# A gather ring of seven places, later eleven, instead of six and ten, with half the scratch for dynamic transfers

## The chip, the cores and the metric

One core of one Trainium2 chip runs the whole program. The metric is the device time of one launch in microseconds (us), the median of several runs.

## The reference

One encoder block over 512 tokens of width 1024. Everything is float32. Cut to what matters here:

```python
h = rms_norm(x, norm_mix_g)
x = x + token_mixers(h, mem, ...)      # HGRN2 scan, short convolution, attention to 256 memory tokens,
                                       # three gated branches, one output projection
h = rms_norm(x, norm_ffn_g)
x = x + peer(h, w_q, sub_keys, u, v)
y = rms_norm(x, final_norm_g)

def peer(h, ...):                      # 8 heads, product keys 128 x 128 -> 16384 experts
    q = (h @ w_q).reshape(T, 8, 2, 128)
    s = einsum('thpd,hpkd->thpk', q, sub_keys)
    top_s, top_i = top_k(s, 16)                    # per half key
    best_s, best_pos = top_k(all pair sums, 16)    # per head
    gate = softmax(best_s)
    # per token: 8 x 16 = 128 experts, a row of u and a row of v each
    act = gelu(einsum('td,thkd->thk', h, u[idx]))
    return einsum('thk,thkd->td', gate * act, v[idx])
```

For every token 128 rows of 1024 numbers of `u` and as many of `v` are fetched by an index that the program has computed. That is the bulk of the traffic.

## The kernel before, in words

The 512 tokens lie in four tiles of 128, one token to a partition; two tiles make a half. The token mixers run over whole halves, the expert part over single tiles.

**The gather.** `u` and `v` stand side by side in one table `uv`, so one expert is a row of 2048 numbers, 8 KB. A gather fetches one expert for each of a tile's 128 tokens, 1 MB, with one indirect transfer from GpSimd (line 510). There are 128 gathers to a tile, 512 in all, numbered g = 0 to 511 in one order that all engines keep. Each lands in a place of a ring. For each gather VectorE takes the dot product of the row's first half with the token's `h2` (line 987, in `dots`), ScalarE takes the Gelu of it (line 770) and multiplies it into a diagonal matrix that already holds the gate (lines 764 and 773), and TensorE multiplies that diagonal with the row's second half in two products of 512 columns and adds them in PSUM, in the tensor `wide` (line 542, `products`). The last of these counts up the semaphore `used`; with it the place is free.

**The ring.** For g below 256 a gather sits in place g modulo `RING`, and GpSimd waits in `wait_free` until gather g - `RING` is used. From g = 256 on (`WIDE_FROM`) four further places are added, which are hT (two of them), oT and mem_kv, tensors of the mixers that are dead by then; gathers 256 to 259 wait for the mixers' last readers, and the order of the places is the tuple `SECOND`. From there gather g waits until gather g - `WIDER` is used. `diag` and `acts` have `WIDER` places. The ring itself is the beginning of `arena`, whose later parts are h2, x2 and the small tensors of the top-k; the scan's tensors overlay the same arena earlier on.

**The order.** `plan()` writes one list of steps for all engines. The mixers of half 0, the output projection, the first queries and keys come first. With the first indices, at 507 us of the profile, the gathers begin, and `spread` lays them between the remaining steps, two to four at a time: first between queries, keys and top-k of tile 0 (gathers 0 to 61, nine to a group of eight heads' worth), then between the convolution of half 1 and the top-k of tile 1 (to 123), then the attention, the gates and branches, output projection and queries of half 1 (to 255), the queries and top-k of tile 2 (to 325), the top-k of tile 3 (to 383), and last gathers alone (384 to 511). "best" (lines 1170 to 1192) and "look" (1206 to 1222) are VectorE's parts of a top-k. VectorE, ScalarE and TensorE each work through the list in order, TensorE with a small swap that puts a projection ahead of the gathers in front of it (`tensor_order`). A gather also waits for its indices, `idx_done`, one count for each 16 gathers. Weights come from SyncE's queue into a ring of four blocks, each loaded when the block four before has been used (line 468).

**The scratch.** `dynamic_dma_scratch_size` is the number of bytes of each SBUF partition that are set aside for the descriptors of transfers that GpSimd issues.

Of the kernel before, what the change touches and what calls it, by code (L numbers as in the profile page):

```python
# [39 lines left out]
NK = 128  # L40
TOP = 16
SLOTS = PH * TOP
RING = 6
WIDER = 10
WIDE_FROM = 256
SECOND = (6, 7, 8, 9, 4, 5, 0, 1, 2, 3)
QH = 8
HQ = PH // QH

# [36 lines left out]
def plan():  # L86
# [71 lines left out]
    def gather(n):  # L158

        nonlocal slot  # L160
        while n > 0:
            t, k = divmod(slot, SLOTS)
            m = min(n, SLOTS - k)
            steps.append(("gather", t, k, m))
            slot, n = slot + m, n - m

            if pending and [s[0] for s in steps if s[0] not in ("gather", "drain", "open", "last", "store")][-1] != "query":
                steps.extend(pending.pop(0))
            if k + m == SLOTS:
                steps.append(("drain", t))  # L170
                if t + 1 < NT:
                    steps.append(("open", t + 1))
                    pending.extend([[], [("last", t)], [("store", t)]])
                else:
                    steps.extend([("last", t), ("store", t)])
# [26 lines left out]
    while slot < NT * SLOTS:  # L202
        gather(RING if pending else SLOTS - slot % SLOTS)
    return steps


def tensor_order(steps):
# [5 lines left out]
    while i < len(steps) - 1:  # L213
        a, b = steps[i:i + 2]
        if a[0] == "gather" and a[3] <= RING and (chunks_of(b) or b[0] in ("logits", "turn_p", "values")):
            steps[i:i + 2] = b, a
# [5 lines left out]
def chunks_of(step):  # L222

    k = step[0]
    if k in ("norm_in", "norm_mem"):
        return [("B" if k == "norm_in" else "A", step)]
    if k == "kv":
        return [("A", (*step, c)) for c in range(2)]
    if k in ("z", "q"):
        return [("A", (*step, c)) for c in range(2)]  # L230
    if k == "v":
        return [("A", (*step, t)) for t in range(NT)]
    if k == "conv":
        return [("A" if step[4] == "C" else "B", step)]
    if k in ("mq", "query"):
        return [("A", step)]
    if k == "branch":
        return [("A", (*step, "gate")), ("B", (*step, "br"))]
    if k == "hg":
        return [("A", (*step, "z")), ("A", (*step, "ss"))]  # L240
    if k == "wout":
        return [("B", step)]
    if k in ("turn", "keys"):
        return [("A", (*step, g)) for g in range(2)]
    return []
# [29 lines left out]
def build(nc, a, out):  # L275
# [19 lines left out]
    with ExitStack() as ctx:  # L295
        def sb(name, shape, dt=F32):
            return ctx.enter_context(nc.sbuf_tensor(name, shape, dt))

        def sem(name):
            return ctx.enter_context(nc.semaphore(name))  # L300
# [32 lines left out]
        tiny = sb("tiny", [P, 32])  # L333
        acts = sb("acts", [P, 3, WIDER])
        diag = sb("diag", [P, WIDER, P])

        junk = qpT[:, :, :].rearrange("p c t -> p (c t)").bitcast(BF16)

        AR = RING * 2 * D + NT * D + TPH * D + 3 * HP * TOP + 2 * PH * NCAND + 3 * SLOTS + TOP * NCAND + 2 * NT * SLOTS
        arena = sb("arena", [P, AR])  # L340
        at = [0]

        def cut(n):
            at[0] += n
            assert at[0] <= AR, at[0]
            return arena[:, at[0] - n:at[0]]
# [14 lines left out]
        at[0] = 0  # L361
        ring = cut(RING * 2 * D).rearrange("p (s n) -> p s n", s=RING)
        h2 = cut(NT * D).rearrange("p (t n) -> p t n", t=NT)
# [38 lines left out]
        gd_done, ge_done, idx_done, gate_done = sem("gd_done"), sem("ge_done"), sem("idx_done"), sem("gate_done")  # L402
        landed = [sem(f"landed{i}") for i in range(WIDER)]
        dot, gel, wgt, dia, used = sem("dot"), sem("gel"), sem("wgt"), sem("dia"), sem("used")
# [10 lines left out]
        def n_of(r, key):  # L415
            return place[r][key] + 1
# [17 lines left out]

        rows_at = [ring[:, i, :] for i in range(RING)]
        rows_at += [hT[:, 4 * i:4 * i + 4, :].rearrange("p k t -> p (k t)") for i in range(2)]
        rows_at += [oT[:, :, :].rearrange("p h t -> p (h t)"), mem_kv[:, :]]

        def spot(g):
            return g % RING if g < WIDE_FROM else SECOND[(g - WIDE_FROM) % WIDER]  # L440

# [3 lines left out]
        def wait_free(engine, g):  # L445
# [3 lines left out]
            elif g < WIDE_FROM:  # L449
                engine.wait_ge(used, 1 + g - RING + 1)  # L450
            elif g < WIDE_FROM + WIDER - RING:
                engine.wait_ge(A_full, n_of("A", ("branch", 1, BRANCH_ORDER[-1], 3, 1, "gate")))
                engine.wait_ge(y0_done, H * HALVES)
                engine.wait_ge(pv_made, H * HALVES)
            elif g < WIDE_FROM + WIDER:
                engine.wait_ge(used, 1 + g - (WIDER - RING) - RING + 1)
# [818 lines left out]
```

## Time and profile before

| | us |
|---|---|
| median of 3 runs | 2032.81 (2032.6 to 2034.97) |
| the profiled execution | 2032.27 |
| span of the profiled execution | 2030.5 |
| TensorE matmul busy | 1782.9 |
| VectorE busy | 1099.1 |
| ScalarE busy | 815.0 |
| GpSimd busy | 563.7 |
| mean granted TensorE clock | 0.965 |

The span runs from the first instruction to the last, the profiled execution's own time is 1.8 us more. Busy times overlap, since the engines work side by side. The profile has a chain of waits as well: it is followed back from the last instruction, at each step to what released it, and so it says whose duration counted at which moment.

### The profile page before, as it was taken

What the parts mean: (1) busy time and instruction counts of PE and PEld (TensorE: products, weight loads), DVE (VectorE), ACT (ScalarE), POOL (GpSimd) and SP (SyncE); (2) the same over time, 40 slices, a digit from 0 to 9 for tenths busy, and PEclk for the clock granted to TensorE, in tenths of its full rate; (3) what the DMA queues carried; (4) which work ended last, traced back from release to release, by engine and by line L of the source; (5) the groups of instructions that cost most, each with busy time, mean ns of one, the idle gap of its engine ahead of it and who ended that gap; (6) DMA issues with size and microseconds to landing.
All of it is one profiled execution on the core that took longest, in us unless ns stands there. A gap on an engine that the chain in (4) does not pass through costs nothing.

```text
span 2030.5 us, 18965 instructions
## 1 busy us (share of the span) xinstructions
PE 1782.9 (88%) x5776; PEld 1063.3 (52%) x5776; DVE 1099.1 (54%) x2941; ACT 815.0 (40%) x2080; POOL 563.7 (28%) x516
## 2 busy tenths in 40 slices
PE   7999898999888889888899999988998779877776
PEld 5558887887545344444466666554554233322222
DVE  2004634113775788864643434467778997544444
ACT  2113225102443444345655554335445444433333
POOL 0000000000333433333333222343444445433331
PEclk8999999999899999998999999999999889999999
DMA  5322222253999999987999999999999999999996
GB/s 210 117 78 86 91 73 94 104 196 125 368 380 366 383 393 400 419 332 281 402 360 355 367 355 402 374 393 406 420 409 377 398 386 405 421 421 421 420 421 287
DMA packets 92949, 644.60 MB, mean 317 GB/s; under 512 B 10288, under 2 KB 11440, under 8 KB 16944
## 3 DMA queue, kind: packets, MB, share of 16 engines
q0 software_dynamic: 73728, 536.90, 65.8%
q1 hardware_dynamic: 18544, 104.39, 13.6%
q10 hardware_dynamic: 576, 2.10, 0.3%
q8 instruction: 46, 0.75, 0.1%
q14 instruction: 55, 0.45, 0.1%
HBM read 641.26 MB, written 2.10 MB: 317 GB/s over the span
## 4 chain that ended last, share of the span: by engine, by line
PE 55%; DMA 18%; DVE 17%; ACT 5%; issue 3%; POOL 0%; DVEq 0%; ACTq 0%; SPq 0%; POOLq 0%
PE bank L533 30%; PE wide L542 21%; DMA arena<-in_uv,arena 18%; DVE arena L987 4%; DVE arena L1173 2%; DVE arena L1170 2%; DVE arena L1192 1%; ACT diag L773 1%; PE wide L641 1%; DVE ys L1177 1%; DVE hT L987 1%; PE bank L555 1%; DVE arena L1215 1%; DVE arena L1217 1%; PE bank L657 1%
## 5 line engine op out<-in xcount | busy, mean ns | idle before, releaser
L542 PE MATMUL wide<-arena,diag 128*128 128x512 f32 x1632 | 781.3, 624 | 150.7 <-ACT diag L773 150.4
L510 POOL DMA_INDIRECT arena<-in_uv,arena x408 | 447.7, 1097 | 1264.9 <-PE wide L542 710.6
L987 DVE CUSTOM_DVE_ANT_0 arena<-arena 128x1024 f32<-128x1024 f32 x408 | 487.9, 1222 | 231.8 <-DMA arena<-in_uv,arena 230.8
L542 PEld LDWEIGHTS wide<-arena,diag 128*128 128x128 f32 x1632 | 310.9, 198 | 566.8 <-issue 301.5
L533 PE MATMUL bank<-hT,W 128*128 128x256 f32 (+2 forms) x1600 | 405.4, 409 | 6.9 <-ACT ys L864 4.5
L533 PEld LDWEIGHTS bank<-hT,W 128*128 128x128 f32 x1600 | 307.1, 193 | 109.4 <-issue 73.8
L770 ACT ACTIVATE acts<-acts 128x1 f32<-128x1 f32 x512 | 102.6, 200 | 584.6 <-DVE acts L987 584.2
L773 ACT ACTIVATE diag<-diag,acts 128x128 f32<-128x128 f32 x512 | 205.7, 402 | 49.0 <-ACT acts L770 2.2
L764 ACT ACTIVATE diag<-cst,arena 128x128 f32<-128x128 f32 x512 | 198.1, 387 | 0.1
L542 PE MATMUL wide<-hT,diag 128*128 128x512 f32 x208 | 105.9, 647 | 27.7 <-ACT diag L773 27.7
L533 PE MATMUL bank<-mx,W 128*128 128x256 f32 x512 | 115.2, 379 | 0.7 <-ACT mx L923 0.7
L533 PEld LDWEIGHTS bank<-mx,W 128*128 128x128 f32 x512 | 97.1, 190 | 25.2 <-issue 13.4
L1131 DVE TENSOR_TENSOR gsb<-gsb,bank 128x256 f32<-128x256 f32 x32 | 13.5, 421 | 153.1 <-PE bank L533 153.1
L510 POOL DMA_INDIRECT hT<-in_uv,arena x52 | 63.9, 1229 | 96.6 <-PE wide L542 87.5
L533 PE MATMUL bank<-ys,W 128*128 128x256 f32 x384 | 90.7, 379 | 0.0
L770 ACT ACT_TABLE_LOAD x68 | 87.2, 1283 | 1.2
L542 PEld LDWEIGHTS wide<-hT,diag 128*128 128x128 f32 x208 | 40.2, 204 | 88.4 <-ACT diag L773 52.4
L533 PEld LDWEIGHTS bank<-ys,W 128*128 128x128 f32 x384 | 73.0, 190 | 9.9
L987 DVE CUSTOM_DVE_ANT_0 hT<-hT,arena 128x1024 f32<-128x1024 f32 x52 | 62.4, 1221 | 28.2 <-DMA hT<-in_uv,arena 28.2
L902 ACT ACTIVATE gsb<-bank 128x256 f32<-128x256 f32 x48 | 18.3, 383 | 141.7 <-PE bank L533 141.5
L1036 DVE TENSOR_TENSOR_SCAN arena<-arena 128x512 f32<-128x512 f32 x4 | 4.9, 1224 | 129.6 <-ACT arena L825 116.0
L542 PE MATMUL wide<-oT,diag 128*128 128x512 f32 x104 | 51.8, 621 | 9.1 <-ACT diag L773 9.1
(165 smaller groups left out, 1469.2 us busy)
## 6 DMA issues: line engine op xcount, KB each, us to landing
W<-in_w_in SPq DMA_DIRECT2D x52, 1024.0 KB, 4.9
W<-in_w_pq SPq DMA_DIRECT2D x16, 1024.0 KB, 7.2
W<-in_w_br SPq DMA_DIRECT2D x24, 512.0 KB, 5.8
W<-in_w_out SPq DMA_DIRECT2D x8, 1024.0 KB, 8.5
arena<-in_uv,arena POOLq DMA_INDIRECT x408, 9.9
W<-in_w_kv SPq DMA_DIRECT2D x4, 1024.0 KB, 13.4
hT<-in_xT SPq DMA_DIRECT2D x4, 512.0 KB, 9.4
arena<-in_x SPq DMA_DIRECT2D x4, 512.0 KB, 6.8
```

The source lines that it names most:

```text
L510: pool.indirect_dma_start(rows_at[spot(g)], None, a["uv"], bass.IndirectOffsetOnAxis(ap=idx[:, t, k:k + 1], axis=0))\
L533: last = mm(outp, lhs(k), rhs(k), start=(k == 0), stop=(k == kc - 1))
L542: last = mm(wide[:, 512 * c:512 * c + 512], diag[:, s, :], rows_at[s][:, D + 512 * c:D + 512 * c + 512], start=False, stop=False, skip_gro ...
L555: last = mm(bank[:, 0:n], ones, sq[:, k, :], start=(k == 0), stop=(k == KD - 1))
L641: last = mm(wide[:, n * P:n * P + P], kdn[d][:, n // 2, n % 2, :], v[:, n // 2, h * P:h * P + P], start=True, stop=True)
L657: last = mm(tp[:, cc], state[d][:, n, :], cumG[d][:, cc], start=False, stop=(d, n) == work[-1], skip_group_check=True)
L764: af(diag[:, spot(g), :], ident, ACT.Copy, scale=gate[:, t, k:k + 1]).then_inc(wgt, 1)
L770: af(acts[:, 1, s:s + 1], acts[:, 0, s:s + 1], ACT.Gelu).then_inc(gel, 1)
L773: af(diag[:, s, :], diag[:, s, :], ACT.Copy, scale=acts[:, 1, s:s + 1]).then_inc(dia, 1)
L987: ve.tensor_tensor_reduce(rows_at[s][:, 0:D], rows_at[s][:, 0:D], h2[:, t, :], 1.0, 0.0, ALU.mult, ALU.add, acts[:, 0, s:s + 1]).then_inc( ...
L1170: tick(ve.max(value[:, i, o_:o_ + 8], source(i)))
L1173: tick(ve.max_index(where[:, i, o_:o_ + 8], value[:, i, o_:o_ + 8], source(i)))
```

## The change

The ring has 7 places of its own and 11 with the four added ones, `SECOND` names the eleven in their new order, and the scratch for dynamic transfers has 4096 bytes of a partition where it had 8192. `arena`, `diag` and `acts` follow from the constants: `arena` is 2048 numbers of a partition (8 KB) longer, `diag` 128 and `acts` 3. Nothing else differs.

```diff
-RING = 6
-WIDER = 10
+RING = 7
+WIDER = 11
 WIDE_FROM = 256
-SECOND = (6, 7, 8, 9, 4, 5, 0, 1, 2, 3)
+SECOND = (7, 8, 9, 10, 4, 5, 6, 0, 1, 2, 3)
...
-    nc = _bacc.Bacc("TRN2", target_bir_lowering=False, num_devices=1, dynamic_dma_scratch_size=8192)
+    nc = _bacc.Bacc("TRN2", target_bir_lowering=False, num_devices=1, dynamic_dma_scratch_size=4096)
```

In `wait_free` the constants mean that gather g waits for gather g - 7 (below 256) or g - 11 (from 260 on) to be used, where it waited for g - 6 or g - 10. In `plan`, `gather(RING if pending else ...)` makes the steps of gathers just after 384 seven long where they were six, so "last" and "store" of tile 2 come after gather 397 and 404 in place of 395 and 401.

## Rows read from the trace of the kernel before

**Rows 1.** The page's head and its busy times of each engine.

```profile
span 2030.5 us, 18965 instructions
...
PE 1782.9 (88%) x5776; PEld 1063.3 (52%) x5776; DVE 1099.1 (54%) x2941; ACT 815.0 (40%) x2080; POOL 563.7 (28%) x516
```

**Rows 2.** Stretches: length, busy of PE, PEld, DVE, ACT, POOL, clock, DMA share, GB/s.

```profile
506.00:700.00 194.00, 164.43 (x473) 90.19 (x473) 137.68 (x459) 81.58 (x229) 72.49 (x65) 0.92 0.95 374
700.00:870.00 170.00, 150.97 (x426) 80.30 (x424) 144.40 (x480) 72.84 (x201) 65.97 (x59) 0.97 0.99 400
...
1040.00:1310.00 270.00, 266.39 (x953) 180.01 (x951) 105.57 (x194) 134.04 (x288) 81.83 (x72) 1.00 0.95 372
...
1440.00:1707.00 267.00, 222.98 (x560) 108.08 (x560) 230.42 (x785) 128.96 (x354) 116.61 (x101) 0.93 0.98 396
...
1745.00:2006.00 261.00, 205.42 (x416) 70.22 (x415) 127.63 (x207) 92.41 (x309) 96.73 (x101) 1.00 1.01 421
```

**Rows 3.** Chain of waits from 506 to 870 us, shares by line.

```profile
by line: DMA arena<-in_uv,arena 32.4%; PE wide L542 25.8%; PE bank L533 9.5%; issue 6.7%; DVE arena L987 5.4%; DVE arena L1173 4.1%; DVE arena L1170 3.0%; DVE arena L1192 2.3%; DVE ys L1177 1.4%; ACT diag L773 1.4%; POOL arena L510 1.2%; DV
```

**Rows 4.** The same from 870 to 1707 us, and its one DMA piece (start, length).

```profile
by line: PE wide L542 34.9%; PE bank L533 28.1%; DVE arena L987 6.2%; DVE arena L1173 3.7%; DVE arena L1170 2.9%; issue 2.7%; DVE arena L1192 2.1%; DVE hT L987 1.5%; DVE ys L1177 1.3%; DVE arena L1215 1.1%; DVE arena L1217 1.1%; DMA arena<-
...
956.22 8.68 DMA arena<-in_uv,arena
```

**Rows 5.** Waits from 506 to 870 us, of VectorE and of TensorE: total, times, longest.

```profile
DVE arena L987 <- DMA arena<-in_uv,arena: 66.5, 45, 5.6
...
PE wide L542 <- ACT diag L773: 48.4, 28, 5.3
```

**Rows 6.** Pieces of the chain from 506 to 870 us: start, length.

```profile
562.25 9.98 DMA arena<-in_uv,arena
617.95 10.93 DMA arena<-in_uv,arena
...
849.83 13.49 DMA arena<-in_uv,arena
```

**Rows 7.** GpSimd's instructions in order of time: start, length, idle before and its releaser.

```profile
609.35 0.98 POOL L510 DMA_INDIRECT arena<-in_uv,arena  x1 [0.75 <-PE wide L542]
611.07 0.94 POOL L510 DMA_INDIRECT arena<-in_uv,arena  x1 [0.74 <-PE wide L542]
616.24 1.40 POOL L510 DMA_INDIRECT arena<-in_uv,arena  x1 [4.23 <-PE wide L542]
617.95 0.94 POOL L510 DMA_INDIRECT arena<-in_uv,arena  x1 [0.32 <-PE wide L542]
```

**Rows 8.** Stretches as in rows 2, from one landing waited for to another.

```profile
512.00:572.00 60.00, 52.66 (x154) 30.01 (x155) 41.51 (x134) 26.93 (x75) 20.53 (x19) 0.89 0.97 386
572.00:629.00 57.00, 50.60 (x156) 29.07 (x155) 40.37 (x133) 23.64 (x68) 20.83 (x19) 0.94 0.96 375
...
747.00:782.00 35.00, 31.22 (x94) 16.90 (x92) 29.65 (x88) 16.30 (x43) 12.01 (x13) 1.00 1.01 420
...
809.00:863.00 54.00, 44.67 (x118) 22.78 (x117) 47.44 (x174) 21.45 (x60) 20.46 (x18) 0.93 1.01 420
```

**Rows 9.** Transfers from 1745 to 2000 us: packets, and us from issue to landing.

```profile
DMA packets 14800, 107.29 MB, mean 421 GB/s; under 512 B 1643, under 2 KB 1643, under 8 KB 1771
...
arena<-in_uv,arena POOLq DMA_INDIRECT x61, 20.6
```

**Rows 10.** VectorE's waits from 1440 to 1707 us: total, times, longest.

```profile
DVE arena L1170 <- ACT ys L936: 19.3, 4, 5.2
...
DVE arena L987 <- DMA arena<-in_uv,arena: 1.2, 1, 1.2
```

**Rows 11.** DMA queues of the whole run: packets, MB, share of 16 engines.

```profile
q0 software_dynamic: 73728, 536.90, 65.8%
```

**Rows 12.** SyncE's queue, what its weight loads waited for: total, times, longest.

```profile
SPq L468 <- PE bank L533: 1266.3, 72, 82.6
```

## The prediction

> **What bounds the kernel now.** The page comes first. Its busy line shows TensorE at 88% and everything else far below [rows 1], which looks like a kernel bound by TensorE. A share over the whole span can't say so, so I cut the span at the places where the list of steps changes its kind and read the stretches [rows 2]: in each the reader should compare the length with the busiest engine, and the last column with the highest value it reaches, 421 GB/s. Four kinds of stretch come out.
>
> - 506 to 870 us, gathers between top-k, queries and convolution: TensorE works 164 of 194 and 151 of 170 us, the transfers run at 374 and 400 GB/s, and a third of the chain is a gather in flight [rows 3].
> - 870 to 1310: mostly TensorE's. It works 266 of 270 us in the gate and branch part [rows 2].
> - 1310 to 1707: VectorE's top-k and TensorE's queries in turn. VectorE is busy 230 of 267 us after 1440 and waits for a landing 1.2 us in all [rows 2, 10]. Over 870 to 1707 the chain has transfers only at its tail, one piece of 8.68 us standing out [rows 4].
> - 1707 to the end: gathers alone. The transfers run at 421 GB/s throughout, a gather lands 20.6 us after its issue [rows 9], and 261 us pass at that rate [rows 2].
>
> One gather is 536.9 MB / 512 = 1.049 MB [rows 11], so at 421 GB/s it takes 2.49 us. This is the price of one place later on.
>
> **What one more place does.** Today's gather g is issued as soon as g - 6 is used. With seven places it waits for g - 7, and g - 7 being used is what releases today's gather g - 1. So with the consumers held fixed, every gather is issued when its predecessor is issued today. In rows 7 the gather of 617.95 would go out at 616.24, and the one of 616.24 at 611.07: the pauses of GpSimd (4.23 us there) move behind one more gather. The same holds with 11 for 10. Whether an earlier issue gives an earlier landing depends on the transfers' rate just then: where it is 420 already, only the queue gets longer.
>
> *506 to 870 us.* The chain has eleven gathers in flight here. The first has no place to wait for, ten are issued by a place becoming free (the first, the second and the last of the ten are in [rows 6]). I bound the gain twice.
>
> From above: what the transfers could have moved more. Eight stretches between 512 and 863 us, from landing to landing, of which rows 8 has four, run at 386, 375, 370, 365, 387, 420, 380 and 420 GB/s over 60, 57, 55, 23, 40, 35, 27 and 54 us. The missing part, (421 - rate) / 421 x length, is 5.0, 6.2, 6.7, 3.1, 3.2, 0.1, 2.6 and 0.1: 27 us. TensorE's waits of 48.4 us and VectorE's waits for landings of 66.5 us in this stretch [rows 5] are larger, so they don't cap it.
>
> From below: each of the ten pieces begins when its gather is issued, and the gather ahead was issued 1.7, 1.7, 1.3, 1.9, 1.8, 1.7, 1.7, 1.4, 2.3 and 1.9 us earlier (617.95 - 616.24 = 1.71 in rows 7 is the second). Three of the ten, with 5.9 us of the 17.4, end in the stretches at 420 GB/s, where nothing can be filled. 11.5 us are left, without counting that the gathers queued ahead of them land earlier too.
>
> I take 14 us, nearer to the lower bound: the rate can't come to 421 in every stretch, since the consumers still stop and start around each top-k with only one gather more of cover. What is late next is TensorE: from 572 to 629 us it is busy 50.6 of 57 us, VectorE 40.4 [rows 8], so both have the room for 4 to 6 us there.
>
> *870 to 1310.* The piece of 8.68 us at 956 [rows 4] starts when the gather before it freed a place; TensorE has products of its own until just before it, so 1 us of it goes. The rest hangs on TensorE and moves forward as a block: what was gained stays, nothing is added.
>
> *1310 to 1707, now with 11 places.* VectorE waits for a landing 1.2 us [rows 10]. An earlier landing is worth nothing, the block moves forward.
>
> *1707 to the end.* Transfers never stop. The finish is where the count of landed gathers stands when this stretch starts, plus the rest at 2.49 us. In the stretch before, the transfers wait for places (396 GB/s, 25 of 421 missing over 267 us = 16 us [rows 2]), so they are always as far ahead of the consumers as the ring allows, and a ring of one more is one gather further: 2.5 us. This is the surest term. The move of "last" by two gathers costs nothing, because eight gathers are in flight (20.6 / 2.49) while VectorE is away.
>
> *What it adds.* No instruction. Scratch and `diag` change addresses alone. SyncE's weight loads share the transfers; they are issued long ahead, for their queue waits 1266 us for TensorE to finish with a block [rows 12] and no wait of TensorE for weights stands among the longest ones. Cost nil, and if that cover were gone, one gather more in the queue, 2.5 us for a load that comes too late.
>
> Sum: 14 + 1 + 0 + 2.5 = 17.5 us off the profiled 2032.27 gives 2014.8. The median of the runs is 0.5 above the profiled execution: 2015.3.
>
> **The Trainium skill against this sum.** The stretch at 421 GB/s is 261 us long [rows 2]. "DMA: Bandwidth & Descriptors", section Specifications, puts the HBM limit of one core at about 358 GB/s. By that rule 374 and 400 GB/s would leave nothing to fill, and the change would be worth nothing before 1707 us; as an estimate it would stay near 2032, which is rivals 1 and 4. By that rule, the trace disagrees: 421 is measured.
> Each gather shows as 73728 / 512 = 144 packets, 9 on each of 16 engines [rows 11]. The same page, section The descriptor swizzle, counts nine read and nine write descriptors per engine for a 1 MiB transfer, and its section Terms gives 16 bytes to one. By it, 4096 bytes hold 256, or 28 gathers, an estimate from that page; by that rule the halved scratch never binds eleven. No row here shows the scratch.
>
> **The rivals.**
> 1. *Only the tail.* The transfers in 506 to 870 us are limited by something other than places: the rates below 421 would be the transfers' own when weights and gathers share them. For it: the share of busy transfer engines there is 0.95 and 0.99 [rows 2], so the engines were seldom empty even at 374. Against it: with weights among them 420 was reached twice [rows 8]. Gain 2.5 + up to 4: 2028 to 2030, say 2029.
> 2. *All of it.* Seven places saturate the stretch: 27 + 3 + 2.5 = 32.5 us, 2000.
> 3. *The scratch binds: slower.* GpSimd must find room in it before it can write a gather's descriptors. 8192 bytes carried eight gathers in flight [rows 9]; half of that is proven for four. If four were the limit, the early ring would act as one of four. A step from six to seven is priced at 14 us, so two steps down are at least 28, and in the top-k stretches after 1310 the lead that covers VectorE's absence shrinks as well: about 2065. It decides as soon as GpSimd's issues are late for something other than TensorE. Against it: six in flight at most gave 420 GB/s already [rows 8], so a limit of six or more costs little.
> 4. *No change beyond the tail because the change doesn't act*, the indices being what gathers wait for: GpSimd's waits before its issues name TensorE's line 542 [rows 7], so this is unlikely; 2030.
>
> **How the numbers follow.** My forecast, a gain of 8 to 26 us, gets 0.66; own range 2007 to 2025. Rival 1 gets 0.14, rival 2 0.08, rival 3 0.06, rival 4 0.03, the remaining 0.03 is slower in ways not named. The time is that of the forecast, 2015. The range has to hold rival 1's 2029 and most of the way to rival 2: 2003 to 2029.5. This kernel's runs tell 0.2%, 4 us, from no change. Faster by more than that: the forecast, rival 2 and a third of rival 1, 0.79. Within: the rest of rival 1, rival 4 and a little of the others, 0.13. Slower: 0.08.
>
> **What would show it.** The stretch from the first gather to the end of tile 1's top-k, 364 us now, should be about 14 shorter, at 385 to 395 GB/s in its first half and above 405 in its second, with VectorE's waits for landings down from 66.5 to near 50. From there to 1707 all should move as one, the same length within 2 us. The last stretch should start one gather further. In the tail, issue to landing should be 2.5 us longer, 23 us. If the first stretch is as long as it was, rival 1 is right; if GpSimd's issues get idle time that is not TensorE's, or the tail runs under 421, it is rival 3. The forecast is wrong if the block between 870 and 1707 gives back what the first stretch gained.

## The result and the profile after

The changed kernel takes 1998.53 us, the median of 4 runs (1995.08 to 2003.59), the kernel before beside it 2032.70. The ratio is 0.9839 with a 95% interval of 0.9818 to 0.9860: by the ratio 33 us faster, 1.6%. The direction is as forecast, the size is nearly double, and the time lies below the range that began at 2003. The profiled execution spans 1996.0 us where it spanned 2030.5.

The head of the page after, to be held against [rows 1]:

```profile
span 1996.0 us, 18965 instructions
...
PE 1774.7 (89%) x5776; PEld 1062.5 (53%) x5776; DVE 1096.8 (55%) x2941; ACT 814.4 (41%) x2080; POOL 574.1 (29%) x516
```

The same instructions, the same busy times within 11 us. What went is mostly waiting. Below are the stretches of the changed kernel, with the columns of [rows 2]. From 845 us on they are cut at the same points of the list of steps as [rows 2] from 870 on. The cut at 700 is at the same time in both, and there the changed kernel is further along:

```profile
506.00:700.00 194.00, 172.50 (x525) 97.15 (x523) 153.25 (x515) 87.00 (x249) 79.76 (x72) 0.97 1.00 415
700.00:845.00 145.00, 131.12 (x368) 70.47 (x369) 128.37 (x423) 67.22 (x183) 62.41 (x52) 0.96 1.00 415
...
1014.00:1284.00 270.00, 266.65 (x954) 180.22 (x952) 104.69 (x194) 134.07 (x287) 81.52 (x72) 1.00 0.95 371
1414.00:1682.00 268.00, 225.59 (x560) 109.29 (x560) 231.23 (x787) 129.37 (x355) 120.12 (x101) 0.92 0.98 399
...
1720.00:1972.00 252.00, 201.61 (x407) 69.10 (x408) 125.42 (x203) 91.34 (x305) 93.21 (x98) 1.00 1.01 427
```

Two things stand out. In the first 194 us of the gathers the transfers now move 415 GB/s where they moved 374, and TensorE has done 172.5 us of work where it had done 164.4. And the last stretch runs at 427 GB/s, which no stretch of [rows 2] or [rows 8] reached. The middle is what it was: 270 us at 266 busy, only 26 us earlier.

The same told by VectorE's dot products, read off its instructions in order of time (a gather's number is its place in that order), in us. These are of one profiled execution each:

| from ... to | before | after | gained |
|---|---|---|---|
| first issue to dot 120 (queries, top-k of tiles 0 and 1) | 370.1 | 345.0 | 25.1 |
| dot 120 to dot 248 (attention, branches, projection) | 448.2 | 446.8 | 1.4 |
| dot 248 to dot 384 (top-k of tiles 2 and 3) | 382.3 | 384.7 | -2.4 |
| dot 384 to dot 511 (gathers alone) | 310.3 | 301.0 | 9.3 |
| one gather, mean of the last 103 | 2.515 | 2.467 | 0.048 |

VectorE's waits for landings and TensorE's for the diagonals in the early stretch of the changed kernel, 506 to 845 us, against [rows 5]:

```profile
DVE arena L987 <- DMA arena<-in_uv,arena: 37.3, 30, 5.6
...
PE wide L542 <- ACT diag L773: 35.2, 23, 5.2
```

66.5 us have become 37.3, the waits of TensorE 35.2 of 48.4. And of the ten pieces with a gather in flight that followed the first one in the chain [rows 6], six are left:

```profile
559.56 7.69 DMA arena<-in_uv,arena
609.02 7.52 DMA arena<-in_uv,arena
635.17 8.65 DMA arena<-in_uv,arena
655.53 10.38 DMA arena<-in_uv,arena
747.09 12.19 DMA arena<-in_uv,arena
811.20 15.27 DMA arena<-in_uv,arena
```

The first two last 7.6 us where their counterparts lasted 10 and 11: the queue ahead of them is shorter as well. In the last stretch a gather lands 22.7 us after its issue, where it was 20.6 [rows 9].

### The profile page after: what moved, and what is told of

Same layout as the page of the kernel before. It is cut to its first block, busy times and chain, and to the rows that moved or that the text cites. A ratio compares the mean times of both kernels' runs of the same rounds, so it can differ in the third digit from the quotient of the medians.

```text
span 1996.0 us, 18965 instructions
## 1 busy us (share of the span) xinstructions
PE 1774.7 (89%) x5776; PEld 1062.5 (53%) x5776; DVE 1096.8 (55%) x2941; ACT 814.4 (41%) x2080; POOL 574.1 (29%) x516
## 4 chain that ended last, share of the span: by engine, by line
PE 57%; DVE 18%; DMA 15%; ACT 5%; issue 3%; POOL 0%; DVEq 0%; SPq 0%; ACTq 0%; POOLq 0%
PE bank L533 31%; PE wide L542 22%; DMA hT<-in_uv,arena 10%; DMA arena<-in_uv,arena 4%; DVE arena L987 4%; DVE arena L1173 3%; DVE arena L1170 2%; DVE arena L1192 1%; DMA oT<-in_uv,arena 1%; DVE hT L987 1%; PE wide L641 1%; DVE ys L1177 1%; ACT diag L773 1%; PE bank L555 1%; PE bank L657 1%
## 5 line engine op out<-in xcount | busy, mean ns | idle before, releaser
L542 PE MATMUL wide<-arena,diag 128*128 128x512 f32 x1668 | 798.4, 623 | 136.4 <-ACT diag L773 136.2
L510 POOL DMA_INDIRECT arena<-in_uv,arena x417 | 473.3, 1135 | 1266.1 <-PE wide L542 722.1
L542 PEld LDWEIGHTS wide<-arena,diag 128*128 128x128 f32 x1668 | 319.1, 198 | 557.0 <-issue 310.3
L987 DVE CUSTOM_DVE_ANT_0 arena<-arena 128x1024 f32<-128x1024 f32 x417 | 497.0, 1221 | 178.8 <-DMA arena<-in_uv,arena 177.3
L542 PE MATMUL wide<-hT,diag 128*128 128x512 f32 x192 | 93.7, 621 | 14.6 <-ACT diag L773 14.6
L987 DVE CUSTOM_DVE_ANT_0 hT<-hT,arena 128x1024 f32<-128x1024 f32 x48 | 57.7, 1222 | 26.1 <-DMA hT<-in_uv,arena 26.1
L542 PEld LDWEIGHTS wide<-hT,diag 128*128 128x128 f32 x192 | 35.7, 196 | 67.6 <-issue 34.2
L510 POOL DMA_INDIRECT hT<-in_uv,arena x48 | 51.8, 1080 | 63.9 <-PE wide L542 52.0
L533 PE MATMUL bank<-W,mx 128*128 128x256 f32 x256 | 56.8, 379 | 1.1 <-issue 1.1
```

The costliest lines, as they stand in the source:

```text
L510: pool.indirect_dma_start(rows_at[spot(g)], None, a["uv"], bass.IndirectOffsetOnAxis(ap=idx[:, t, k:k + 1], axis=0))\
L533: last = mm(outp, lhs(k), rhs(k), start=(k == 0), stop=(k == kc - 1))
L542: last = mm(wide[:, 512 * c:512 * c + 512], diag[:, s, :], rows_at[s][:, D + 512 * c:D + 512 * c + 512], start=False, stop=False, skip_gro ...
L987: ve.tensor_tensor_reduce(rows_at[s][:, 0:D], rows_at[s][:, 0:D], h2[:, t, :], 1.0, 0.0, ALU.mult, ALU.add, acts[:, 0, s:s + 1]).then_inc( ...
```

## The experiments

All are compared with the kernel before, measured beside them on the same chip; the ratio stands with its 95% interval.

| kernel | early, late places | median us | ratio |
|---|---|---|---|
| scratch 4096 alone | 6, 10 | 2031.6 | 1.0009 (0.9999 to 1.0019) |
| longer arena as well | 6, 10 | 2030.9 | 1.0000 (0.9986 to 1.0014) |
| early place only | 7, 10 | 2009.4 | 0.9892 (0.9875 to 0.9908) |
| late place only | 6, 11 | 2021.9 | 0.9954 (0.9938 to 0.9970) |
| one fewer each | 5, 9 | 2071.1 | 1.0194 (1.0177 to 1.0211) |
| no added places | 7, 7 | 2016.5 | 0.9938 (0.9922 to 0.9955) |
| scratch 1024 | 7, 11 | 2000.4 | 0.9849 (0.9832 to 0.9865) |
| more places | 8, 11 then 17 | 1994.1 | 0.9823 (0.9807 to 0.9840) |
| before, arena on 256 | 6, 10 | 2023.0 | 0.9960 (0.9945 to 0.9974) |
| changed, arena off 256 | 7, 11 | 2007.6 | 0.9886 (0.9866 to 0.9906) |
| more places, arena on 256 | 8, 11 then 17 | 1986.1 | 0.9782 (0.9761 to 0.9802) |
| the kernel of the row above again | 8, 11 then 17 | 1988.0 | one run |
| more places without the eighth, arena on 256 | 7, 11 then 17 | 1990.1 | 0.9799 (0.9778 to 0.9819) |
| before, all but the arena on 256 | 6, 10 | 2026.7 | 0.9983 (0.9974 to 0.9993) |
| changed, all on 256 | 7, 11 | 1997.6 | 0.9837 (0.9823 to 0.9852) |
| more places, all on 256 | 8, 11 then 17 | 1984.2 | 0.9768 (0.9752 to 0.9784) |

**Which part of the change?** Four kernels take it apart. Scratch alone:

```diff
-    nc = _bacc.Bacc("TRN2", ..., dynamic_dma_scratch_size=8192)
+    nc = _bacc.Bacc("TRN2", ..., dynamic_dma_scratch_size=4096)
```

> The kernel before with the scratch at 4096 bytes and nothing else; six and ten places. Theory A (places): the 34 us come from the places alone, so this is within 4 us of the kernel before, about 2032, the early stretch (first gather to the block of gates) 364 us long and the last stretch at 421 GB/s. Theory B (scratch): the descriptors in a smaller area speed the transfers up; then the last stretch runs at 427 GB/s here too, worth about 5 us, 2027, and any part of the early gain that is the scratch's shows as well.

Measured: no change, 421 GB/s at the end. Then with the arena longer too:

```diff
-        AR = RING * 2 * D + NT * D + ...
+        AR = (RING + 1) * 2 * D + NT * D + ...
```

> The kernel before with the scratch at 4096 bytes and the arena 8 KB longer, so that h2, x2 and the top-k tensors lie at the addresses of the changed kernel but for the 512 bytes of diag; still six and ten places, the seventh is never used. Theory A (places): 2032. Theory C (addresses): the transfers' rate or VectorE's or TensorE's reads depend on where the tensors lie; then this is where the 421 to 427 GB/s of the last stretch comes from, about 2027, and the first run of this set is not faster.

No change either, 421 GB/s. Neither the scratch nor the length of the arena is the cause. This didn't clear the addresses, as later runs showed: this arena began at 127968 of a partition, the changed kernel's at 128512, because `diag` and `acts` were one place longer there (addresses here and below are those of the compiled programs). The expectation had named 512 of those 544 bytes and made nothing of them.

The early place only, and the late place only:

```diff
 RING = 7
-WIDER = 11
-SECOND = (7, 8, 9, 10, 4, 5, 6, 0, 1, 2, 3)
+WIDER = 10
+SECOND = (7, 8, 9, 4, 5, 6, 0, 1, 2, 3)
```

> The changed kernel with seven places up to gather 255 and ten after. Theory A splits the gain: the seventh early place gives the 25 us that the first stretch lost, the eleventh gives the start of the last stretch (4 us) and, if a deeper queue is what lifts the rate there, the 5 us of the rate too. So about 2032.7 - 25 = 2007, with the last stretch at 421 GB/s if depth lifts the rate and at 427 if it is the scratch or the addresses (then 2002).

```diff
-RING = 7
+RING = 6
 WIDER = 11
-SECOND = (7, 8, 9, 10, 4, 5, 6, 0, 1, 2, 3)
+SECOND = (7, 8, 9, 10, 6, 4, 5, 0, 1, 2, 3)
...
-        rows_at = [ring[:, i, :] for i in range(RING)]
+        rows_at = [ring[:, i, :] for i in range(RING + 1)]
```

> Six places up to gather 255, eleven from gather 256 on, scratch 4096, the addresses of the changed kernel. Theory A: the first stretch stays at 364 us, the last begins one gather further and runs at 427 GB/s if depth lifts the rate: 2032.7 - 4 - 5 = 2024. If the rate stays at 421, 2029. With the third run the two gains should add up to the 34 us of the change.

The early place gives 22 us, the kernel with the late one 9, together 31 of the 33. Those 9 are not the place's alone, as the runs on alignment below show: this kernel's arena begins where the changed kernel's does, at 128512, and six and ten places with the arena on a multiple of 256 take 2023.0 against its 2021.9. The early stretch of the first, up to 840 us:

```profile
506.00:700.00 194.00, 171.40 (x528) 97.81 (x527) 151.65 (x515) 87.49 (x248) 78.66 (x71) 0.97 1.00 412
700.00:840.00 140.00, 124.74 (x358) 66.93 (x356) 121.33 (x404) 60.38 (x165) 56.49 (x50) 0.99 1.01 413
```

That is 98% of 421. The last stretch of the early-place kernel runs at 2.510 us a gather, that of the late-place kernel at 2.471. The expectation had read this as "depth lifts the rate": with ten places 2.51, with eleven 2.47.

**How steep is it, and is depth the rate?** One place fewer in both parts (`SECOND` is shortened to fit, the scratch is 4096 bytes, the arena as long as before), and seven throughout:

```diff
-RING = 6
-WIDER = 10
+RING = 5
+WIDER = 9
```

> One place fewer than the kernel before in both parts: five, later nine, scratch 4096, the arena as long as before. Theory A (the early stretch lacks places, and the rate of the transfers grows with how many gathers are queued): the early stretch gets longer by more than the 25 us that the step from six to seven took off, since fewer places hurt more each; the last stretch starts 2.5 us or more later and takes 2.55 us for each gather where ten places took 2.51 and eleven 2.47: 4 us over its 110 gathers. Together about 2074. Rival D (the seventh and eleventh place only removed a special collision): the steps below six and ten are worth about one gather each, 2.5 us: 2036 to 2040.

```diff
 RING = 7
-WIDER = 11
-SECOND = (7, 8, 9, 10, 4, 5, 6, 0, 1, 2, 3)
+WIDER = 7
+SECOND = (4, 5, 6, 0, 1, 2, 3)
```

> The changed kernel without the four places added at gather 256: seven throughout. Theory A: the first stretch is as in the changed kernel; the top-k stretches after 1310 lengthen, since VectorE now waits for landings there, and in the last stretch the five gathers in flight give a lower rate, 2.6 to 2.8 us for each. 11 to 10 late places cost 10.8 us; three further steps at least as much each, 2043 or more. Rival D: 4 x 2.5 us for the four places, 2009.

With five places the early transfers run at 346 and 371 GB/s, against 374 and 401 with six:

```profile
506.00:700.00 194.00, 160.10 (x455) 86.41 (x454) 125.65 (x414) 75.83 (x214) 62.35 (x59) 0.90 0.89 346
700.00:840.00 140.00, 118.53 (x340) 63.05 (x339) 110.89 (x379) 54.55 (x151) 51.56 (x46) 0.99 0.93 371
```

The stretch from the first issue to dot 120 takes 396 us with five places, 363 to 370 over the six kernels with six, 345 to 350 over the seven with seven. The theory of places holds for the early part. It falls for the rate: the last stretch takes 2.504 us a gather with nine places and 2.498 with seven throughout (13.1 us from issue to landing there), no slower than with ten. The forecast of 2043 or more for seven throughout missed by 27 us; the stretch from dot 248 to dot 384, which it expected to lengthen, took 386.1 us against 384.7 in the changed kernel. From dot 384 to dot 511 it takes 315.2 us against 308.7 with ten: three places, 2.2 us each, which is no more than one gather each.

**The scratch, pushed further.**

```diff
-    nc = _bacc.Bacc("TRN2", ..., dynamic_dma_scratch_size=4096)
+    nc = _bacc.Bacc("TRN2", ..., dynamic_dma_scratch_size=1024)
```

> The changed kernel with 1024 bytes of scratch. The Trainium skill's page DMA: Bandwidth & Descriptors (The descriptor swizzle, Terms) counts nine descriptors of 16 bytes on each engine for a gather; by it 1024 bytes hold 64, seven gathers, an estimate. If that is what binds, GpSimd's issues in the last stretch come late by its own and not by TensorE, no more than seven gathers are in flight there, the time from issue to landing falls from 22.7 to at most 18 us and the rate to that of ten places or less: 2004 to 2010. If the scratch doesn't bind at 1024 either, 1998.5 as the changed kernel.

GpSimd's instructions in the last stretch, with 1024 bytes of scratch (start, length, idle before and its releaser):

```profile
1803.28 1.57 POOL L510 DMA_INDIRECT hT<-in_uv,arena  x1 [0.86 <-issue]
1805.71 1.57 POOL L510 DMA_INDIRECT oT<-in_uv,arena  x1 [0.86 <-issue]
```

and with 4096:

```profile
1800.09 0.94 POOL L510 DMA_INDIRECT mem_kv<-in_uv,arena  x1 [1.53 <-PE wide L542]
1802.51 0.94 POOL L510 DMA_INDIRECT arena<-in_uv,arena  x1 [1.48 <-PE wide L542]
```

Now GpSimd no longer waits for TensorE. It starts at once, and the instruction itself takes 1.57 us where it took 0.94. That the added time is a wait for room in the scratch is the reading that fits the count below; the trace doesn't name what it waits for. A gather lands 16.7 us after its issue in place of 22.7, and 16.7 / 2.47 is 6.8 in flight. So 1024 bytes do bind, at seven gathers. By the Trainium skill's count on the page "DMA: Bandwidth & Descriptors" (The descriptor swizzle and Terms: nine descriptors of 16 bytes on each engine for such a gather) 1024 bytes hold 64 descriptors, 64 / 9 = 7 gathers, an estimate, and the trace agrees with 6.8. But the time didn't move (2000.4, and 427 GB/s at the end): seven in flight are enough, and the other places serve as landed stock between the transfers and the top-k. Rival 3's mechanism exists at 1024 bytes. At 4096 it doesn't act: 22.7 / 2.467 is 9.2 in flight there, and GpSimd waits for TensorE.

**More places.** Here gathers take places from a list in the order in which they come free; `diag` has 11 and `acts` 24 places of their own.

```diff
+        rows_at += [h2[:, 2:4, :].rearrange("p t n -> p (t n)")]     # up to gather 220
...
+        rows_at += [mx[:, :], keys[:, :]] + [W[:, i, :] for i in range(WSLOTS)]   # from gather 334
```

> More places than the changed kernel: the unused half of h2 is an eighth early place up to gather 220, and from gather 334 on mx, keys and the four weight blocks, dead by then, make seventeen; diag and acts get rings of their own of 11 and 24. Theory A: the early stretch runs at 415 of 427 GB/s with seven places, 9.5 us are missing and half of that comes back; from 334 on places no longer hold the transfers back, and of the 17.5 us that 399 GB/s over 268 us lack against 427 about 12 come back (the places come only in the second half of the stretch, 7 to 15); the rate in the last stretch rises a little more, 2.45 us each, 2 us. Together 1998.5 - 5 - 12 - 2 = 1980. Rival E (saturated at seven and eleven): 1996 or more.

Measured 1994.1, a gain of 4.5 us on the changed kernel where 18 were expected. The last stretch was back at 2.503 us a gather with 37.9 us from issue to landing: 37.9 / 2.50 is fifteen gathers in flight, at a slower rate than nine had given in the changed kernel. Transfers from 1760 to 1950 us:

```profile
DMA packets 10989, 80.07 MB, mean 421 GB/s; under 512 B 1218, under 2 KB 1218, under 8 KB 1218
```

Depth was refuted a second time, and the question became what the kernels with 427 GB/s had in common. It was where the arena begins: 128512 in the changed kernel and in the one with six and eleven places, 125440 with 1024 bytes of scratch, each a multiple of 256. In the others it was 224, 192 or 128 past one.

**Alignment.** An unused tensor of 32 bytes ahead of the arena, in the kernel before and in the changed one:

```diff
+        pad = sb("pad", [P, 8])
         arena = sb("arena", [P, AR])
```

> The kernel before with an unused tensor of 32 bytes ahead of the arena, which then begins at 132096 of a partition, a multiple of 256, where it began at 132064. Runs so far: all three kernels whose arena began at a multiple of 256 (the changed kernel, the one with six and eleven places, the one with 1024 bytes of scratch) took 2.47 us for a gather in the last stretch and 309 ns for nearly every 8 KB packet; the six others took 2.50 to 2.51 and 314 ns, with 7, 9, 10 or 17 places. Theory F (alignment): 2.47 and 309 ns here too, 5 us off in the last stretch and 1 to 3 in the early one, about 2025. Theory G (eleven places have it, by their number): 2.51, 2031.

> The changed kernel with the same 32 bytes ahead of the arena, which then begins at 32 past a multiple of 256; eleven places as before. Theory F: 2.50 us a gather, 314 ns a packet, 6 us slower than the changed kernel, about 2005. Theory G: no change, 1998.5.

Both came out as the alignment had it. Transfers from 1760 to 1950 us in the kernel before, with its arena aligned:

```profile
DMA packets 11132, 81.11 MB, mean 427 GB/s; under 512 B 1234, under 2 KB 1234, under 8 KB 1234
```

and in the changed kernel with its arena misaligned:

```profile
DMA packets 10974, 79.93 MB, mean 421 GB/s; under 512 B 1219, under 2 KB 1219, under 8 KB 1219
```

Six and ten places reach 427, seven and eleven fall to 421. It isn't `diag`, the diagonals' tensor: it begins on a multiple of 256 in this misaligned kernel and 224 past one in the aligned kernel before. 32 bytes are worth 8.4 us to the kernel before and cost the changed one about as much (2007.6 against 1998.5, not measured side by side). Alignment and the two places account for the whole: 2031.4 - 2023.0 = 8.4 for the first, 2031.4 - 2007.6 = 23.9 for the second, together 32.3 of 33.

The kernel with more places, arena aligned, with and without the eighth early place:

```diff
+        pad = sb("pad", [P, 32])
         arena = sb("arena", [P, AR])
...
-EXTRA_UNTIL = 220
+EXTRA_UNTIL = 0
```

> The kernel with an eighth early place and seventeen late ones, its arena moved from 128 past a multiple of 256 onto one. It took 1994.1 with 314 ns a packet. Theory F: 309 ns, 2.47 us a gather, about 6 us less, 1988. Theory G: 1994.

> The same without the eighth early place: seven up to gather 255, eleven to 333, seventeen from 334, arena on a multiple of 256. The early stretch took 347 us with seven and with eight places, so the eighth should be worth nothing (saturated) and this should be within 2 us of the kernel with it; if it was worth something that the run before hid, this is 3 us or more slower.

1986.1 and 1990.1. The eighth place is worth 4 us, all of it in the stretch to dot 120 (343.4 against 347.9). The expectation had taken it for nothing.

**Which bytes have to be aligned?** The places outside the arena begin 160 past a multiple of 256 in all kernels so far. Moving them by 96 bytes, once with the arena held off and twice with it on:

```diff
+        pad1 = sb("pad1", [P, 24])
         keys = sb("keys", [P, HP * NK])
...
+        pad2 = sb("pad2", [P, 40])     # 40 in the first two, 8 in the best kernel
         arena = sb("arena", [P, AR])
```

The third of the four runs below is no moved kernel, for all that its label says: it is the one with more places and only the arena aligned once more.

> The kernel before with hT, oT, mem_kv, the weight blocks, ys, mx and keys moved by 96 bytes onto multiples of 256 (they began 160 past one), and the arena left 224 past one. Theory F1 (each gather whose row lands at a multiple of 256 is faster, by itself): 4 of the 10 late places are aligned now, where none was (2.51 us a gather) and 6 of 10 were with the arena alone (2.468): about 2.48 in the last stretch, and the early stretch, all in the arena, unchanged; 2028. Theory F2 (something that lies in the arena, the indices or h2, has to be aligned, whatever the places): 2.51, 2031.

> The changed kernel, whose arena lies on a multiple of 256 already, with the other tensors moved onto one as well. F1: the last 4 of 11 places join; from 2.508 with no place aligned and 2.467 with 7 of 11, a line gives 2.444 with all, 2.5 us over the last stretch, 1996. F2: 2.467, 1998.5.

> A second look at the kernel with an eighth early and seventeen late places, arena aligned, the ten added places not: 2.480 us a gather again and 1986.

> The same kernel with all seventeen places on multiples of 256. F1: its 10 misaligned places join, 2.480 goes to 2.444, 4 us over the last stretch, 1982. F2: 1986, no change.

The kernel before with only the places outside the arena aligned, 1760 to 1950 us:

```profile
DMA packets 11058, 80.57 MB, mean 424 GB/s; under 512 B 1226, under 2 KB 1226, under 8 KB 1226
```

Half the way from 421 to 427 with 4 of 10 places aligned, and the arena with the indices and h2 as misaligned as before. So what the transfers write to is what counts, and not the indices or h2 (F2 falls). The line that F1 drew is not right either. The changed kernel with all places aligned gained nothing (427 and 1997.6): four misaligned places of eleven cost nothing that the rate shows. With ten of seventeen misaligned it is 425 GB/s both times (the second, a single run, gave 1988.0):

```profile
DMA packets 11094, 80.84 MB, mean 425 GB/s; under 512 B 1229, under 2 KB 1229, under 8 KB 1229
```

The packets' own times tell why a share of misaligned places doesn't cost its share. Each gather is 128 packets of 8 KB; taken in order of start, 128 to a gather, for gathers 400 to 499, their mean time for each place in its turn (median over the turns) is, in ns:

| kernel | misaligned places in a row | their gathers in turn | the aligned ones after them |
|---|---|---|---|
| before, arena on 256 | 4 of 10 | 309.0, 309.0, 309.2, 309.3 | 309.1, 309.0, ... |
| before, all but the arena on 256 | 6 of 10 | 309.0, 309.1, 313.3, 314.6, 314.7, 314.5 | 309.8, 309.0, ... |
| more places, arena on 256 | 10 of 17 | 309.0, 309.1, 309.3, 309.2, 310.2, 313.1, 313.8, 313.8, 313.8, 312.9 | 309.8, 309.2, 309.0, ... |
| before | 10 of 10 | 313.1 to 314.7 | none |

The same kernel has both times, and they follow the place that is written. The first two to four gathers of a misaligned run are as fast as aligned ones, those behind them take 313 to 315 ns, and one or two after the run it is over. Four in a row end before the slow time is reached. Why it takes two in one kernel and four in another no run separates: the misaligned places begin 224 past a multiple in the one and 160 in the other.

With all seventeen places aligned it is 427 and 1984.2 us. That is 2 us less than 1986.1 where F1 expected 4, and the intervals of the two overlap. The best kernel's stretches:

```profile
506.00:700.00 194.00, 175.34 (x529) 99.28 (x527) 152.93 (x519) 86.53 (x249) 81.66 (x73) 0.96 1.00 421
700.00:845.00 145.00, 130.22 (x373) 70.87 (x373) 130.23 (x429) 68.69 (x186) 60.90 (x53) 0.98 1.01 420
1410.00:1678.00 268.00, 224.00 (x562) 108.56 (x560) 232.49 (x790) 129.55 (x355) 123.84 (x107) 0.93 1.01 421
1678.00:1960.00 282.00, 237.80 (x496) 86.70 (x496) 153.32 (x251) 114.57 (x375) 117.21 (x112) 1.00 1.01 427
```

It is 2.3% faster than the kernel before (0.9752 to 0.9784), and the transfers run at 420 or 421 GB/s in the top-k stretches shown, where they ran at 374, 400 and 396 [rows 2]. What is left there is close to their own rate.

## Why the prediction was right or wrong, point by point

**What bounds the kernel** was read rightly: the early stretch by places, 870 to 1310 by TensorE, 1310 to 1707 by VectorE and TensorE, the end by transfers. But 421 GB/s was not the transfers' ceiling, as the kernel before reaches 427 with its arena on a multiple of 256.

**The early term, 14 us: this step failed, in size.** The two bounds, 11.5 and 27, were sound: the changed kernel gained 25.1. The choice between them was not. I took a value near the lower one, because the consumers' stops around each top-k "with only one gather more of cover" would keep the rate from 421, at 385 to 395 in the first half. The rate went to 412 and 413 GB/s with the arena misaligned, 98% of 421, and VectorE's waits for landings went to 37.3 us and not to "near 50". The lower bound counted only the last issue of each piece (1.7 us), and left out what the sentence behind it says, that the gathers queued ahead come earlier too. [Rows 7] had shown it: the gather one ahead of the critical one moves by 5.2 us, not 1.7. With seven places the pieces in the chain are 2.3 and 3.4 us shorter at 560 and 609 us and four of them are gone.

Of the 25.1, about 20 are the place: with the arena misaligned the stretch takes 370.1, 367.2 and 368.2 us with six places and 349.1, 347.7 and 349.8 with seven. About 2 are the alignment (366.9 and 366.0 with six, 344.8 to 348.5 with seven), which is no more than such executions differ by; the rest is that difference. One kernel doesn't fit: with only the places outside the arena aligned this stretch took 362.6 us, though its gathers land in the arena. Its weight blocks were aligned too; no run separates that.

The sum also held the consumers fixed. They weren't quite: for nearly the same early work TensorE was busy 315.4 us at a mean granted clock of 0.94 before, and 303.6 us at 0.97 after (the first line is before, the second after):

```profile
506.00:870.00 364.00, 315.40 (x897) 170.49 (x896) 282.07 (x938) 154.43 (x429) 138.47 (x123) 0.94 0.97 386
506.00:845.00 339.00, 303.62 (x893) 167.62 (x892) 281.62 (x937) 154.22 (x430) 142.17 (x124) 0.97 1.00 415
```

How much of the gain passes through that is not shown.

**The piece at 956 us, 1 us:** 1.4 over the whole stretch from dot 120 to 248.

**1310 to 1707, nothing:** from dot 248 to dot 384 2.4 us were given back. Over both blocks, dot 120 to dot 384, the changed kernel is 1.0 us longer, so "the same length within 2 us" held. The transfers in the block that was 1440 to 1707 run at 399 GB/s for 396, still held back by places, as the sum had it.

**The last stretch, 2.5 us:** the mechanism and the size hold for the place. In misaligned kernels ten places give 308.2 to 310.3 us from dot 384 on and eleven 305.7; aligned it is 304.1 and 301.0.

**What the change adds, nil: this is the step that took the time out of the range.** "Scratch and `diag` change addresses alone" was the sentence, and addresses were worth 8 us, 5 of them in the last stretch. The kernel before began its arena 224 bytes past a multiple of 256; `diag` and `acts` growing by one place (544 bytes with the rounding) put it on one, by chance. Halving the scratch moved everything by 4096 bytes, which leaves that remainder as it was. No row of the trace before could show it, since 421 GB/s looked like the transfers' ceiling everywhere. An address that shifts is an edit, and it was costed at nothing without a bound.

With 20 us for the early term the sum would have been 23.5 and the time 2009, inside the range; the change with its arena held off a multiple of 256 measured 2007.6. The 8 us of the alignment make it 2001 by the sum and 1998.5 as measured.

**The rivals.** Rival 2, 2000 us with a chance of 0.08, comes nearest in time, and partly by luck: its 27 us assumed 421 GB/s without a gap, of which the place gave about 20, and it had nothing for the alignment. Rivals 1 and 4 are refuted by the early place alone, which is worth 22 us. Rival 3's limit exists at 1024 bytes and seven gathers. Its price, 28 us for four in flight, took gathers in flight and places for the same thing. With seven in flight and eleven places no time was lost; four in flight was not tried. As to the HBM limit of about 358 GB/s that the Trainium skill's page "DMA: Bandwidth & Descriptors" states in its section Specifications: the trace disagrees, the changed kernel moves 415 GB/s over 339 us.

## What to carry to other kernels

Where a ring between transfers and engines shows a rate below the transfers' own and the engines stop and go, one more place moves every queued transfer ahead by its predecessor's pause. The last transfer's own shift is then too low an estimate (11.5 us here), and the whole missing rate (27) is the upper bound; the place gave about 20. Steps get smaller as the rate nears the ceiling: here about 28, 20 and 0 to 4 us for the sixth, seventh and eighth place. Look also at where each landing buffer begins; a change of any tensor's size shifts all that are laid out behind it, and here that was 8 us of the 33.

## What the hardware showed that was not expected

- **Where the rows land sets the transfers' rate.** With all ten or eleven landing places off a multiple of 256 bytes of a partition, an 8 KB packet took 314 ns on average and the 16 engines moved 421 GB/s; with the six or seven in the arena on one, 309 ns and 427. The Trainium skill's page "DMA: Bandwidth & Descriptors", section How a descriptor splits into AXI transactions, says that a descriptor is split into transactions of 256 bytes, and that a read which does not start on such a boundary fetches bytes it doesn't use and pays for them. Here it was the address written to that moved, and the trace shows a cost there too: about 1.6% of a packet's time.
- **The cost of a misaligned landing comes late.** It shows only from the third or fifth misaligned gather in a row on, so four places of ten or eleven side by side cost nothing.
- **Full rate needs few gathers in flight, but the kernel needs many places.** 6.8 in flight gave 427 GB/s as nine did, and about five (13.1 us from issue to landing, 2.5 us each) were as fast as ten and more in the misaligned kernels.
- **A scratch that is too small doesn't stop the kernel.** With 1024 bytes GpSimd's instruction grew from 0.94 to 1.57 us and the transfers went on at 427 GB/s.
